# Unsplit fp32 products, weights by GpSimd gathers, and three of eight cores without tokens

## What was changed

The split is gone: no w_hi, w_lo, h_hi, h_lo; ki, k, v and conv units are single fp32 products of the loaded slot with h_in. The ring has 12 slots. The weight loads move from SyncE's queue to GpSimd, as gathers with a table of row numbers; on cores 1, 3 and 5 the table points out of bounds from unit 17 on, so that these gathers move nothing, and these cores get zeros for tokens. The chunks lie on cores 0, 2, 4 and 6, the sample on 7. SyncE's other transfers follow the plan without a lag of 10 units. The taps are done by VectorE, in four parts for each half of the channels.

```diff
-RING_RAW, RING_HI = 9, 3
-AHEAD = 3
+RING = 12
 NU = 512
 UNIT = 4 * NU
 CLOSED = -1.0e38
-SPLIT = ("ki", "k", "v", "cb", "ca")
 FF_CHUNKS = 5
 XT_AFTER = 0
+TAP_PARTS = 4
+SKIPPED = 1 << 24
+FILL = 5
+WORKERS = (0, 2, 4, 6, 7)
...
+def row_table(works):
+
+    out = np.zeros((P, 0), np.int32)
+    for n, (name, i, u, cnt) in enumerate(make_plan()):
+        first = u if name == "last" or (name in ("gate", "up") and i == FF_CHUNKS) else i * cnt + u
+        skipped = not works and n >= RING + FILL
+        out = np.concatenate([out, np.arange(P, dtype=np.int32)[:, None] + (SKIPPED if skipped else P * first)], 1)
+    return np.ascontiguousarray(out.astype(np.int32))
+
...
+            for part in range(TAP_PARTS):
+                follow(e + 2 + part, "taps", TAP_PARTS * i + part)
...
-        at_raw = place[0]
-        w_raw = sb("w_raw", [P, RING_RAW, UNIT])
-        w_lo = sb("w_lo", [P, RING_RAW, UNIT], f32r, offset=at_raw)
-        w_hi = sb("w_hi", [P, RING_HI, UNIT], f32r)
...
-            def load_unit(n):
-                if n >= RING_RAW:
-                    sp.wait_ge(units_used, n - RING_RAW + 1)
-                sp.dma_start(w_raw[:, n % RING_RAW, 0:width(n)], weights(n)).then_inc(raw_full[n % RING_RAW], 16)
...
+            sp.dma_start(rows[:], a["rows"]).then_inc(rows_in, 16)
             for t in (1, 0):
                 sp.dma_start(x_tok[:, t, :], a["x_keys"][t * P:(t + 1) * P, :]).then_inc(x_in[t], 16)
-            for n in range(N + RING_RAW + 1):
-                if n < N:
-                    load_unit(n)
-                if n > RING_RAW:
-                    for step, arg in after[n - RING_RAW - 1]:
-                        if step in steps:
-                            steps[step](arg)
+            for n in range(N):
+                for step, arg in after[n]:
...
+            def load_unit(n):
+                if n >= RING:
+                    pool.wait_ge(units_used, n - RING + 1)
+                table = weights(n)
+                g.indirect_dma_start(
+                    w_raw[:, n % RING, 0:width(n)], None, table.rearrange("u p c -> (u p) c"),
+                    bass.IndirectOffsetOnAxis(rows[:, n:n + 1], 0),
+                    bounds_check=P * table.shape[0] - 1, oob_is_err=False).then_inc(raw_full[n % RING], 16)
+
+            pool.wait_ge(rows_in, 16)
             for n in range(N):
...
-                raw = w_raw[:, n % RING_RAW, :]
-                if name in SPLIT:
-                    hi, lo = w_hi[:, split_no[n] % RING_HI, :], w_lo[:, n % RING_RAW, :]
-                    pe.wait_ge(hi_ready, split_no[n] + 1)
-                    pe.wait_ge(lo_ready, split_no[n] + 1)
-                else:
-                    pe.wait_ge(raw_full[n % RING_RAW], 16 * (n // RING_RAW + 1))
+                raw = w_raw[:, n % RING, :]
...
-                        w = slice(k * NKI, (k + 1) * NKI)
-                        mm(B[0][0:NKI, 0:KEYS], hi[:, w], h_hi[:, k, :], start=k == 0, stop=False)
-                        mm(B[0][0:NKI, 0:KEYS], hi[:, w], h_lo[:, k, :], start=False, stop=False)
-                        done = mm(B[0][0:NKI, 0:KEYS], lo[:, w], h_hi[:, k, :], start=False, stop=k == KD - 1)
+                        pe.wait_ge(h_scaled, 5 + k // 4)
+                        done = mm(B[0][0:NKI, 0:KEYS], raw[:, k * NKI:(k + 1) * NKI], h_in[:, k, :],
...
-                        w = slice(k * P, (k + 1) * P)
-                        mm(out, hi[:, w], h_hi[:, k, :], start=k == 0, stop=False)
-                        mm(out, hi[:, w], h_lo[:, k, :], start=False, stop=False)
-                        done = mm(out, lo[:, w], h_hi[:, k, :], start=False, stop=k == KD - 1)
+                        done = mm(out, raw[:, k * P:(k + 1) * P], h_in[:, k, :], start=k == 0, stop=k == KD - 1)
...
-                        w = quarter(kk)
                         for out, g in groups:
-                            tok = slice(g * P, (g + 1) * P)
-                            first, last = start and kk == 0, stop and kk == 3
-                            mm(out[:], h_hi[:, k, tok], hi[:, w], start=first, stop=False)
-                            mm(out[:], h_hi[:, k, tok], lo[:, w], start=False, stop=False)
-                            done = mm(out[:], h_lo[:, k, tok], hi[:, w], start=False, stop=last)
+                            done = mm(out[:], h_in[:, k, g * P:(g + 1) * P], raw[:, quarter(kk)],
+                                      start=start and kk == 0, stop=stop and kk == 3)
                 elif name in ("q", "ga", "gb", "co", "ao", "o", "down"):
...
-            def high(n):
-                if n not in split_no:
-                    return
-                m = split_no[n]
-                sc.wait_ge(raw_full[n % RING_RAW], 16 * (n // RING_RAW + 1))
-                if m >= RING_HI:
-                    sc.wait_ge(units_used, split_units[m - RING_HI] + 1)
-                fn(w_hi[:, m % RING_HI, 0:width(n)], w_raw[:, n % RING_RAW, 0:width(n)], ACT.Copy).then_inc(hi_ready, 1)
...
-            def low(n):
-                if n not in split_no:
-                    return
-                dve.wait_ge(hi_ready, split_no[n] + 1)
-                w = width(n)
-                v.tensor_tensor(w_lo[:, n % RING_RAW, 0:w], w_raw[:, n % RING_RAW, 0:w],
-                                w_hi[:, split_no[n] % RING_HI, 0:w].bitcast(f32), ALU.subtract).then_inc(lo_ready, 1)
...
             def scaled(m):
-                b = m % 4
+                b, g = m % 4, 1 - m // 4
                 dve.wait_ge(x_T, m + 1)
-                if m >= 2:
-                    dve.wait_ge(h_hi_ready, m - 1)
-                    dve.wait_ge(h_lo_ready, m - 1)
-                v.tensor_tensor(h_f[:, m % 2], bank[X_BANKS[b]][:].rearrange("p (k t) -> p k t", t=P),
+                v.tensor_tensor(h_in[:, 4 * b:4 * b + 4, g * P:(g + 1) * P], bank[X_BANKS[b]][:].rearrange("p (k t) -> p k t", t=P),
                                 G_MIX[:, 4 * b:4 * b + 4].unsqueeze(2).broadcast_to([P, 4, P]), ALU.mult).then_inc(h_scaled, 1)
...
+            def taps_(n):
+                c, part = n // TAP_PARTS, n % TAP_PARTS
+                upto = -(-TAPS * (part + 1) // TAP_PARTS)
+                for k in range(-(-TAPS * part // TAP_PARTS), upto):
+                    for j in range(4 * c, 4 * c + 4):
+                        window = u_all[:, j, P - T - PAD + k:P - PAD + k]
+                        if k:
+                            dve.wait_ge(tap_added, 4 * (TAPS * c + k) + j - 4 * c - 3)
+                            v.scalar_tensor_tensor(out=acc[:, j, :], in0=window, scalar=conv_w[:, j, k:k + 1], in1=acc[:, j, :],
+                                                   op0=ALU.mult, op1=ALU.add).then_inc(tap_added, 1)
+                        else:
+                            v.tensor_scalar(acc[:, j, :], window, conv_w[:, j, 0:1], CONV_B[:, j:j + 1], ALU.mult, ALU.add)\
+                                .then_inc(tap_added, 1)
...
-        c = min(core, chunks)
+        c = min(WORKERS.index(core), chunks) if core in WORKERS else chunks
         prompt = c < chunks
         mine = xp[c * T:(c + 1) * T] if prompt else xs
+        if core not in WORKERS:
+            mine = np.zeros_like(xs)
         before = chunks - 1
         slots = [xp[s * T:(s + 1) * T] if prompt and s >= 0 else np.zeros_like(mine) for s in range(c - before, c)]
```

More of the change, by code:

```diff
@@ L59, in make_plan @@
     return units + part("last", FF_CHUNKS, 4)
+def row_table(works):
[5 more added lines that the diff above has]
+    return np.ascontiguousarray(out.astype(np.int32))
 def build(nc, a, o):
-    f32, f32r = mybir.dt.float32, mybir.dt.float32r
+    f32 = mybir.dt.float32
     ALU, ACT = mybir.AluOpType, mybir.ActivationFunctionType
@@ L89, in build @@
     end = {x[:2]: n for n, x in enumerate(units) if x[2] == x[3] - 1}
-    split_units = [n for n, x in enumerate(units) if x[0] in SPLIT]
-    split_no = {n: m for m, n in enumerate(split_units)}
     after = [[] for _ in range(N)]
@@ L268, in __call__ @@
                 return t
-        at_raw = place[0]
-        w_raw = sb("w_raw", [P, RING_RAW, UNIT])
-        w_lo = sb("w_lo", [P, RING_RAW, UNIT], f32r, offset=at_raw)
-        w_hi = sb("w_hi", [P, RING_HI, UNIT], f32r)
+        w_raw = sb("w_raw", [P, RING, UNIT])
         ident, ones, fold = sb("ident", [P, P]), sb("ones", [P, P]), sb("fold", [P, P])
@@ L286, in build @@
         eps = sb("eps", [P, 1])
+        rows = sb("rows", [P, N], mybir.dt.int32)
         stat = sb("stat", [P, 2])
@@ L298, in build @@
         at_h = place[0]
[L299 to L302, removed]
+        h_in = sb("h_in", [P, KD, KEYS])
+        x_own, g_ffn, g_final = (sb(n, [P, 2, NU]) for n in ("x_own", "g_ffn_sb", "g_final_sb"))
+        h2, h2_own = sb("h2", [P, 2, NU]), sb("h2_own", [P, KD, T])
+        late = Region(at_h, 4 * KD * KEYS)
         m_own = late("m_own", [P, KD, T])
         mc = late("mc", [P, 2, NU])
-        x_own = late("x_own", [P, 2, NU])
         x1 = late("x1", [P, 2, NU])
```

(110 more changed lines are left out.)

## The computation

```python
h = rms_norm(x, g_mix)                       # x: 256 or 64 tokens x 2048
z = h @ w_in                                 # a, b, q, k, v, qi, ki, wi, ga, gb
u = a * sigmoid(b)                           # 1024 channels
conv_pre = causal_depthwise_conv(u, conv_w) + conv_b        # 31 taps
score = sum_h wi * relu(qi @ layer_norm(ki).T)              # over admissible keys
attn_o = softmax(q @ k.T over the top-k keys) @ v           # 16 heads of 128
c = silu(layer_norm(conv_pre)) @ w_conv_out
m = sigmoid(ga) * c + sigmoid(gb) * (attn_o @ w_attn_out)
x = x + m @ w_out
h = rms_norm(x, g_ffn)
x = x + (silu(h @ w_gate) * (h @ w_up)) @ w_down            # 5632 wide
y = rms_norm(x, g_final)
# outputs: y, and the last conv rows, k, v and ki of prompt and sample, all fp32
```

## Baseline

| | before |
|---|---|
| time, median of 3 runs | 958.39 us (944.56 to 998.65) |
| profiled execution, slowest core's span | 939.6 us (all cores 927.5 to 939.6) |
| TensorE busy | 731.1 us (78%) |
| VectorE, ScalarE, GpSimd busy | 192.3, 155.1, 118.7 us |
| HBM read | 298.49 MB, 320 GB/s over the span |
| three fp32r products of k (L596 to L598), each | 256 of 291, 284, 284 ns |
| w_lo on VectorE (L983) | 49 of 2349 ns |
| w_hi on ScalarE (L804) | 49 of 1895 ns |
| taps on GpSimd (L520, L528) | 56.4 + 60.7 us |
| mean granted clock | 0.976 on die 0, 0.979 on die 1 (medians 0.977, 0.980) |

### One profiled run, no edit

The page is one execution under the profiler, slowest core; times in us unless marked ns, Lnnn a source line. Parts: engine busy times, 40 slices in busy tenths (PEclk is TensorE's granted clock), DMA queues, the critical chain, the costliest instruction groups (busy, mean ns, idle before and its releaser), DMA issues.

```text
span 939.6 us, 8674 instructions; the slowest of 8 cores (927.5 to 939.6 us)
## 1 busy us (share of the span) xinstructions
PE 731.1 (78%) x3641; PEld 360.2 (38%) x3641; DVE 192.3 (20%) x279; ACT 155.1 (17%) x177; POOL 118.7 (13%) x132
## 2 busy tenths in 40 slices
PE   3969999699999999999776766676666666566665
PEld 3756557376667666655221211111111111111311
DVE  3433563335454313231010100000000000000001
ACT  4312213254353311242000200000000000000000
POOL 0000000000999991000000000000000000000000
PEclk9979999799999999999999999999999999999999
DMA  8999999689999999998999999999999999999993
GB/s 273 306 333 341 301 318 321 218 266 340 338 338 339 322 337 314 334 301 274 307 339 349 344 332 344 342 345 333 345 346 336 335 345 344 329 341 344 341 331 118
DMA packets 47667, 300.78 MB, mean 320 GB/s; under 512 B 7535, under 2 KB 10095, under 8 KB 12045
## 3 DMA queue, kind: packets, MB, share of 16 engines
q1 hardware_dynamic: 46765, 299.66, 95.4%
q10 hardware_dynamic: 864, 0.57, 0.2%
HBM read 298.49 MB, written 1.71 MB: 320 GB/s over the span
## 4 chain that ended last, share of the span: by engine, by line
DMA 51%; PE 45%; DVE 2%; ACT 1%; issue 1%; ACTq 0%; SPq 0%; DVEq 0%
DMA w_raw<-in_w_down 14%; DMA w_raw<-in_w_gate 14%; PE A L628 10%; DMA w_raw<-in_w_up 8%; PE B L628 4%; PE H L607 4%; PE H L596 3%; PE H L609 3%; PE H L608 3%; PE H L597 3%; PE H L598 3%; DMA kT<-in_cache_kT 3%; DMA w_raw<-in_w_gate_last 3%; DMA w_raw<-in_w_down_last 3%; DMA w_raw<-in_w_o 3%; DMA w_raw<-in_w_ao 2%
## 5 line engine op out<-in xcount | busy, mean ns | idle before, releaser
L646 PE MATMUL H<-w_raw,h_own 128*64 128x512 f32 x640 | 157.4, 616 | 89.2 <-DMA w_raw<-in_w_up 46.9
L983 DVE TENSOR_TENSOR w_lo<-w_raw,w_hi 128x2048 fp32r<-128x2048 f32 (+1 forms) x49 | 114.7, 2349 | 30.6 <-ACT w_hi L804 30.4
L646 PEld LDWEIGHTS H<-w_raw,h_own 128*64 128x64 f32 x640 | 39.6, 138 | 205.5 <-DMA w_raw<-in_w_up 82.4
L628 PE MATMUL B<-w_raw,act 128*64 128x512 f32 x320 | 78.7, 616 | 40.3 <-DMA w_raw<-in_w_down 40.3
L804 ACT ACTIVATE w_hi<-w_raw 128x2048 fp32r<-128x2048 f32 (+1 forms) x49 | 92.7, 1895 | 57.4 <-DMA w_raw<-in_w_k 30.4
L628 PE MATMUL A<-w_raw,h_own 128*64 128x512 f32 x384 | 91.0, 603 | 0.0
L520 POOL TENSOR_TENSOR tap<-u_all,conv_w_sb 128x256 f32<-128x256 f32 x62 | 56.4, 911 | 237.0 <-DVE u_all L1121 232.1
L596 PE MATMUL H<-h_hi,w_hi 128*128 128x256 f32 x256 | 74.4, 291 | 2.6 <-issue 2.6
L597 PE MATMUL H<-h_lo,w_hi 128*128 128x256 f32 x256 | 72.8, 284 | 0.0
L598 PE MATMUL H<-h_hi,w_lo 128*128 128x256 f32 x256 | 72.7, 284 | 0.0
L1223 DVE SCALAR_TENSOR_TENSOR hid<-H,rstd,silu_t 128x512 f32<-128x512 f32 (+1 forms) x6 | 4.2, 706 | 331.3 <-PE H L646 289.1
(11 more groups left out here) (198 smaller groups left out, 572.0 us busy)
## 6 DMA issues: line engine op xcount, KB each, us to landing
w_raw<-in_w_gate SPq DMA_DIRECT2D x40, 1024.0 KB, 26.1
w_raw<-in_w_up SPq DMA_DIRECT2D x40, 1024.0 KB, 26.0
w_raw<-in_w_down SPq DMA_DIRECT2D x40, 1024.0 KB, 26.0
w_raw<-in_w_k SPq DMA_DIRECT2D x16, 1024.0 KB, 9.2
w_raw<-in_w_q SPq DMA_DIRECT2D x16, 1024.0 KB, 11.9
w_raw<-in_w_v SPq DMA_DIRECT2D x16, 1024.0 KB, 8.5
w_raw<-in_w_ga SPq DMA_DIRECT2D x16, 1024.0 KB, 8.9
w_raw<-in_w_ao SPq DMA_DIRECT2D x16, 1024.0 KB, 9.6
```

What stands on the lines that cost most here:

```text
L628: done = mm(out[j][halves[h], :], own, raw[:, quarter(2 * j + h)], start=start and name != "down", stop=stop and name != "down")
L646: done = mm(out[halves[h], :], own[:, 2 * u + kk, :], raw[:, quarter(2 * kk + h)], start=start and kk == 0, stop=stop and kk == 1)
L983: v.tensor_tensor(w_lo[:, n % RING_RAW, 0:w], w_raw[:, n % RING_RAW, 0:w], w_hi[:, split_no[n] % RING_HI, 0:w].bitcast(f32), ALU.subtract) ...
```

## On the chip

Slower: a run takes 3.3% more time than it did.

| | before | after |
|---|---|---|
| time, median of 4 runs each on one chip | 952.82 us | 980.28 us (978.12 to 981.25) |
| span of the profiled run, slowest core | 939.6 us | 979.2 us |
| ratio | | 1.033, 95% interval 1.027 to 1.039 |
| spans of cores 0, 2, 4 | 934.1 to 939.6 us | 868.8 to 877.8 us |
| spans of cores 6 and 7 | 927.5 and 935.0 us | 977.7 and 979.2 us |

The change makes the kernel 3.3% slower. The ratio leaves out one slow run of the kernel before, 998.65 us, which its median of 952.82 us counts in, so it is larger than 980.28 / 952.82. The slowest core now is core 7, beside core 6, and not one of those whose neighbour is idle.

What follows compares the result with a forecast made beforehand. The prediction took TensorE as the limit, or level with it, in the first 430 us and weight loading at 340 GB/s in the feed-forward part. Its sum was 939.6 + 49 - 9 - 15 - 8 = 957 us, range 875 to 990.

Steps and rivals of the forecast that it cites:

- The main cause: First 430 us: unsplit fp32 products cost TensorE about 0.85 us against 0.70 for three fp32r, adding 49 us over all units.
- 15 us credited for a wait that stayed: The 17 us wait for cached keys, queued on SyncE behind weight loads, should go: 11 us idle TensorE, about 4 half clock.
- The ring: At the heavy stage's end, 12 full slots instead of 9 give back 3 x 3.1 = 9 us.
- The taps: On VectorE the taps replace its work on w_lo and stay off the path; no time was added for them.
- The start: At the kernel's start the splits of h and the first weights leave the path, saving some 8 us.
- The neighbour: Feed-forward part: a neighbouring pair leaves each core 340 GB/s; 6 and 7 both load, so idle cores help only the others.

## Afterwards

### Why the prediction was wrong

I forecast 957 us, within 2% of before, in a range of 875 to 990. The kernel took 980.28 us against 952.82, a ratio of 1.033 (1.027 to 1.039): inside the range, but clearly slower and not level. One fault lies in the forecast itself. The sum started from 939.6 us, the span of one execution, and its terms add 17 us to it, 1.8%, just within the 2%. I read its end, 957 us, as a time, beside a median time of 958.39 us, and so a forecast loss looked like none. Measured as spans, the slowest core went from 939.6 to 979.2 us, and core 7 from 935.0 to 979.2, 44.2 us where the terms had 17.

**The main cause, which the prediction had: an unsplit fp32 product costs TensorE more than three fp32r ones.** For 512 columns it is 0.85 us against 0.70, and I summed this to 49 us over the k, v, conv and ki units. The traces of core 7 have TensorE busy 452.7 us instead of 400.1 up to the last heavy unit, 52.6 us more. With this part of the change alone, and loads, taps, places and ring as before, the kernel took 982.14 us against 939.07 (ratio 1.044), with 51.9 us more of TensorE in that stage. The work taken from ScalarE and VectorE (92.7 us of w_hi, 114.7 of w_lo) had run beside TensorE; with the products alone changed, TensorE's idle time up to the last heavy unit fell by 9.4 us only (37.5 to 28.1).

**The step that failed most: 15 us credited for a wait that stayed.** The prediction said that the wait for cached keys near 170 us came from their place behind the weights on SyncE and would go with it: 11 us of idle TensorE and 4 us at half clock. TensorE's wait was 8.3 us after the change and 8.2 before. The place in the queue was only 3.4 us of the way from the scores that free the buffer to the keys; that part did go. The other part, from issue to landing, was 7.8 us and became 11.9. While the keys were on their way core 7's DMA engines were busy 0.95 to 1.01 of the time; where its neighbour loaded nothing they were busy 0.49, the keys landed 3.5 us after the issue, and TensorE had no such wait. I had read the queue's order from the diff, and not the time of the issue from the trace. The 15 us were also too much for all of it: on core 0 of the kernel before, TensorE was idle 8.6 + 0.7 us there, and the twelve products behind the wait took 5.4 us instead of 3.0, so some 12 us.

**The ring, the second step that failed: 9 us expected, about 4 there.** Compared directly on one chip, the changed kernel took 975.73 us with 12 slots and 979.65 with 9. More was indeed loaded ahead: in the changed kernel 292 GB/s over 478 us is 3.5 MB more than 311 over 437.6 in the kernel before, worth 10 us at 340 GB/s. Yet the rest of core 7's run was 3.8 us longer than before. About 5 us of that gap of 14 is the rate (337 instead of 341 GB/s over some 430 us), and most of the rest the last loads. After the bulk of the weights had landed, at about 958 us, it took 14 us until the last product on them was done, against 6 us before; for the last 6 us of loading the DMA share was 0.06, as much as one engine of sixteen is (core 7 of the changed kernel; length, busy us of five engines, granted clock, DMA share, GB/s):

```profile
960.00:964.00 4.00, 3.49 (x16) 0.97 (x16) 0.00 (x0) 0.00 (x0) 0.00 (x0) 1.00 0.18 76
964.00:970.00 6.00, 4.42 (x20) 1.14 (x20) 0.69 (x1) 0.69 (x2) 0.00 (x0) 1.00 0.06 23
```

On another chip the changed kernel streamed at 340 GB/s, and the part after the last heavy unit took 493.1 us instead of 501.2. Why the rate and the end differed was not tried.

**The taps, the third: put at nothing.** 240 of them at 0.27 us hold VectorE, and a copy of keys behind them makes TensorE wait 4.5 us at 336 us; the granted clock was 0.50 for the 3 us after. With the split kept, the same taps stood in one queue with w_lo, and TensorE waited 12.4 us for w_lo and 9.0 us for scores.

**The start: right in size, by luck.** I put 8 us on the splits leaving the path of the start. With the products alone changed, TensorE's waits there fell by 3.7 us (14.5 to 12.6 for the first transposes, 9.2 to 7.4 for those of ki). The other 7.4 us went only with the weights off SyncE's queue. What made them was VectorE waiting for the first cached keys, 15.8 us in the kernel before: with the weights back in that queue, behind 12 slots, it was 34.6 us, and the kernel took 987.74 us. So the queue was worth something at 30 us of the run and only 3.4 us at 170. Another 5.5 us of idle TensorE, short waits in the split units that no term had, went with the split.

**The size of the main term.** In TensorE's busy time it was 3.6 us too low, 49 against 52.6. By the unit it was lower still: a v unit takes 7.07 us from its start to the next start, where it took 5.70, so 1.4 us more and not 1.2. That the busy time didn't grow by as much as 1.4 us a unit would make it may be the granted clock, 0.92 over the first 60 us before and 1.00 after; it was not worked out.

**The neighbour: right.** I assumed that 340 GB/s is what a pair leaves each of its cores, and that the idle cores help all but 6 and 7. Cores 0, 2 and 4 streamed at 421 to 422 GB/s and ended at 869 to 878 us, cores 6 and 7 at 978 and 979. With core 6 idle as well, core 7's span was 868.6 us. The Trainium skill (HBM Reference, Specifications) has a core that streams alone at about 425 GB/s and each of two at about 358; the 421 here agree, and the 337 to 341 are some 5% below.

The account of core 7: 935.0 + 52.6 - 12.2 + 3.8 = 979.2 us, where 52.6 is busy TensorE, 12.2 its idle time up to the last heavy unit and 3.8 what follows. Against the prediction's terms, 3.6 us were missing in the fp32 products, and of 32 us credited to the wait, the start and the ring only 8.4 arrived.

### What to carry to other kernels

Before trading work on helper engines for passes of TensorE, look at which engine is full in that stage: 207 us taken from two engines that weren't bought back 9 us, and 52 us put on the one that was made the stage 42 us longer. When cores are left idle, the gain lies with their neighbours, so a fifth worker that must share a pair leaves the streaming part as long as it was; a single shared pair sets it. A wait for a DMA has two parts, issue and landing: read both times from the timeline before crediting the queue. And a sum that starts from a span forecasts a span: compare it with a span.

### What the runs showed of the hardware that was not expected

- The same 256 KB of keys, issued between 160 and 190 us on core 7: with the neighbour idle they landed 3.5 us after issue; behind weights in SyncE's own queue 7.3 to 7.8 us (three traces); beside gathers in GpSimd's queue 8.3 to 12.7 us (four traces, with 9 or 12 slots). A queue of their own did not make them land sooner after the issue there.
- At the start it did: keys issued by SyncE at 27 us among twelve weight units in its own queue landed after 33 us, and in the changed kernel, with the weights on GpSimd's queue, VectorE never waited for them (with the split kept it still waited 10.3 us). The Trainium skill (DMA: Bandwidth & Descriptors, SWDGE vs HWDGE vs iDMA) has each DMA engine take the two kinds of queues in turn. The start is in line with that; the later landings don't show it.
- A gather of 128 rows of 8 KiB held GpSimd 0.99 us, a third of the 3.1 us in which its data moved. Gathers streamed at 336 to 341 GB/s beside a loading neighbour, where plain loads had 340 to 342, and at 421 to 422 alone.
- The kernel before took 939.07, 952.82 and 959.57 us on three occasions; the changed one 980.28 and 975.73. In the runs around 959.57 us cores 2 and 3 set the time, at a granted clock of 0.944 to 0.955 where the other six had 0.972 to 0.986. Why these two had less was not tried.
